# The expert list of a sparse layer made by partitions, clears and first weights ahead of the first inputs, and ten matmuls on ones

## The chip, the cores and the metric

The kernel runs on one core of one Trainium2 chip. The metric is the device time of one execution in microseconds (us). The core has TensorE (PE in the rows; its weight loads are PEld), VectorE (DVE), ScalarE (ACT), GpSimd (POOL) and SyncE (SP, which here issues all DMAs).

## The reference, cut to what matters

Two transformer blocks over 256 tokens of width 2048 in fp32. The change lies in the first block's mixture of experts, `hier_moe`: each token picks one of 4 groups and, in it, its 2 best of 8 experts; the output sums the chosen experts with their weights.

```python
g_sel = jnp.argmax(pg, axis=-1)
top_p, top_i = lax.top_k(pe, EXPERT_TOPK)
top_w = top_p / jnp.sum(top_p, axis=-1, keepdims=True) * p_g[:, None]
eid = g_sel[:, None] * EXPERTS_PER_GROUP + top_i
for e in range(N_EXPERTS):
    a = jax.nn.silu(ht @ w1[e]) * (ht @ w3[e])
    y = y + combine[:, e:e + 1] * (a @ w2[e]).astype(jnp.float32)
```

## The kernel before

The program has three parts on every engine. Part A (`run(0, A)`) is the attention block up to the routing. Then comes the expert loop, and `run(1, BC)` computes the second block's two layers. Within A and BC each engine walks a list of steps written out by hand (`order_a`, `order_bc`); a step waits for the steps of other engines that it needs through semaphores that count finished steps. SP streams the weights of A and BC through landing slots.

**The end of part A.** After the last projection, VectorE makes the logits, finds group and experts (`top`), and TensorE counts with five small matmuls (`cum`, lines 1355 to 1359) how many tokens go to each expert and which place each token has. VectorE then runs the steps `place` (lines 2178 to 2199), `pick`, `list` and `weights`.

- `place`: tokens are grouped into tiles of CAP = 32 places, each tile for one expert. `incl` is the running number of tiles per expert, the same 32 numbers on all 128 partitions.
- `pick` (lines 2201 to 2206): builds the 0/1 matrix `SG` that gathers the tokens of tile 0, sets `pick_ready`, and clears `AT`, `H1T`, `H3T` and `SL1`.
- `list` (lines 2208 to 2212): for each tile i, the expert is the number of entries of `incl` that are at most i. It compares 48 x 32 elements on each partition (constants `tile` hold 0 to 47), reduces them to 48 numbers and converts these, with the number of tiles, to integers in `sti`.
- `weights` (lines 2171 to 2175): the two routing weights of each token.

On TensorE `gather(0)` (line 1411) waits for `pick_ready`, ScalarE copies the result (line 1746), `gather_t(0)` (line 1419) transposes it and sets `gt_full`. All engines then load the number of tiles from `sti` (VectorE at line 2297).

**Before the loop, VectorE** runs `inputs(0)` (lines 2326 and 2330), which waits for `gt_full`, scales and shifts the gathered tokens into `XG` and sets `xg_ready`; then four clears (lines 2335 to 2338) and `weigh(0, True)` (lines 2309 to 2315), the output weights of tile 0.

**The loop** runs once per tile (32 here, one expert each). A tile has 12 weight slots of 1 MB: 4 of w1, 4 of w3, 4 of w2, in `ring`. The 12 slots of tile 0 are loaded during the end of part A (line 1019). A later load of slot s (line 1032) waits until TensorE has used that slot in the tile before (`w_used`), and needs the expert number from `sti`. TensorE, per tile: for each of slots 0 to 7 the products of `XG` with the slot (line 1447, in fours side by side in the array), each followed by `scatter(s)` (line 1433), which adds the previous tile's output back to the tokens; then the gather and transposes of the next tile, and slots 8 to 11 (line 1471). `scatter(0)` waits for `oe_ready`, which VectorE sets at the top of its loop with line 2342. So the order on VectorE is `inputs(0)`, clears, `weigh(0)`, line 2342.

```python
            with pe.Fori(0, tiles) as i:
                pe.wait_ge(moe["xg_ready"], i + 1)
                ...
                    mm.then_inc(moe["w_used"], 1)
                    if s == 0:
                        pe.wait_ge(moe["oe_ready"], i + 1)
                    ...
                    scatter(s).then_inc(moe["y_full"], 1)
```

Of the kernel before, what the change touches and what calls it, by code (L numbers as in the profile page):

```python
# [19 lines left out]
ALU = mybir.AluOpType  # L20
ACT = mybir.ActivationFunctionType
AX = mybir.AxisListType
# [4 lines left out]
P = 128  # L27
D = 2048
S = 256
# [38 lines left out]
def _const_cols():  # L68
    at = 0
    for name, n in (("ident", 128), ("tri", 128), ("rot1", 128), ("rot2", 128), ("rot3", 128),  # L70
                    ("cos1", 256), ("sin1", 256), ("cos2", 256), ("sin2", 256), ("cos3", 256),
                    ("sin3", 256), ("causal", 512), ("band", 256), ("icount", 64), ("slot", 128),
                    ("group", 4), ("rev", 8), ("tile", 48), ("cap", 8)):
        CONST[name] = (at, n)
        at += n
    return at
# [5 lines left out]
def constants():  # L82

    t = np.zeros((P, NCONST), np.float32)

    def put(name, a):
        lo, n = CONST[name]
        t[:, lo:lo + n] = np.asarray(a, np.float32).reshape(P, n)

    p = np.arange(P)  # L90
    put("ident", np.eye(P))
    put("tri", p[:, None] < p[None, :])
    pos = np.arange(S, dtype=np.float32)
    for n, (head, rd, theta) in enumerate(((128, 32, 500000.0), (64, 16, 500000.0), (64, 64, 10000.0))):
        half = rd // 2
        rot = np.zeros((P, P))
        cos, sin = np.ones((P, S)), np.zeros((P, S))
        j = np.arange(half, dtype=np.float32)
        if n < 2:
            inv = np.float32(theta) ** (-(j * np.float32(2.0)) / np.float32(rd))  # L100
        else:
            inv = np.float32(theta) ** (-j / np.float32(half))
        ang = (pos[None, :] * inv.astype(np.float32)[:, None]).astype(np.float32)
        for b in range(0, P, head):
            for q in range(half):
                rot[b + half + q, b + q] = -1.0
                rot[b + q, b + half + q] = 1.0
                for r in (b + q, b + half + q):
                    cos[r], sin[r] = np.cos(ang[q]), np.sin(ang[q])
        put(f"rot{n + 1}", rot)  # L110
        put(f"cos{n + 1}", cos)
        put(f"sin{n + 1}", sin)
    q = p[:, None, None] + P * np.arange(NT)[None, :, None]
    k = np.arange(S)[None, None, :]
    put("causal", np.where(k <= q, 0.0, NEG))
    put("band", np.where((k <= q) & (q - k < 128), 0.0, NEG)[:, 1])
    tok = np.arange(16)
    put("icount", np.broadcast_to(np.stack([1.0 / np.minimum(tok + 1, w) for w in POOL_WINDOWS])[None], (P, 4, 16)))
    put("slot", np.broadcast_to(np.tile(np.arange(CAP), P // CAP)[None], (P, P)))
    put("group", (p[:, None] // CAP) == np.arange(P // CAP)[None])  # L120
    put("rev", np.broadcast_to(np.arange(8, 0, -1)[None], (P, 8)))
    put("tile", np.broadcast_to(np.arange(48)[None], (P, 48)))
    put("cap", np.broadcast_to(CAP * np.arange(8)[None], (P, 8)))
    return t

# [252 lines left out]
def order_a():  # L378
# [205 lines left out]
    o.add("pe", "cum")  # L584
    o.misc.append(("cum",))
    o.add("dve", "place")
    o.add("dve", "pick")
    o.add("dve", "list")
    o.add("dve", "weights")
# [203 lines left out]
def program(nc, t):  # L793
    with ExitStack() as ctx:
# [175 lines left out]
        slotp = rt[:, 1024:1088].rearrange("p (t n) -> p t n", t=NT)  # L970
        tmp2 = rt[:, 1088:1216].rearrange("p (k t n) -> p k t n", k=2, t=NT)
        eid = rt[:, 1216:1280]
        cmp48 = rt[:, 1536:3072].rearrange("p (i e) -> p i e", e=32)

        def M_of(tt):
            return MM[:, tt, :]
# [67 lines left out]
        def _(pe):  # L1044
# [126 lines left out]
                            mm = pe.matmul(bank[:, 0:S], w[:, kk, :], h[:, rows[kk], :], start=(z == 0 and i == 0), stop=stop)  # L1171
                mm.then_inc(done[k]["pe"], 1)

            READ = {"adaT": "adaT", "wiT": "wi", "ssx": "ssx", "nrm": "nrm", "rot": "rot", "cum": "place", "ssum": "ssum", "rcol": "rcol", "dn": "dn", "bvT": "bvT", "qss": "qrms"}
            FIRST_SS = (("wb", KD - 1), ("cq", 0), ("ckv", 0), ("wc", KD - 1))
            LAST = {"cq": 5, "ckv": 3}

            def run(k, o):
# [20 lines left out]
                for step in o.steps["pe"]:  # L1199
# [134 lines left out]
                    elif what == "qss":  # L1334
                        n = step[1]
                        if n == 0:
                            misc_free(("qss",))
                        needs(k, "act", o, "evac", ("q", n))
                        for tt in range(NT):
                            mm = pe.matmul(psM[:, 8 * tt + n:8 * tt + n + 1], W(aSQ + n % 2)[:, 0, P * tt:P * tt + P], ones[:, 0:1],  # L1340
                                           start=True, stop=True, skip_group_check=True)
                    elif what == "pmm":
                        g, dc = step[1]
                        needs(k, "dve", o, "pool", g, 1)
                        if (g, dc) == (0, 0):
                            pe.wait_ge(aux_in, 32)
                        bank = bank_of(step)
                        for c in range(2):
                            mm = pe.matmul(bank[:, 0:S], PW[:, g, c, P * dc:P * dc + P], pooled(g)[:, c, :],
                                           start=(c == 0), stop=(c == 1))  # L1350
                    elif what == "cum":
                        misc_free(step)
                        needs(k, "dve", o, "top")
                        tri = K("tri")
                        pe.matmul(psM[:, 0:32], tri, M_of(0), start=True, stop=True)
                        pe.matmul(psM[:, 32:64], ones[:, :], M_of(0), start=True, stop=False)
                        pe.matmul(psM[:, 32:64], tri, M_of(1), start=False, stop=True)
                        pe.matmul(psM[:, 64:96], ones[:, :], M_of(0), start=True, stop=False)
                        mm = pe.matmul(psM[:, 64:96], ones[:, :], M_of(1), start=False, stop=True)
                    elif what == "h2t":  # L1360
                        tt, q = step[1]
                        bank = bank_of(step)
                        needs(k, "dve", o, "res", ("wo", KD - 1))
                        for c in range(4):
                            mm = pe.transpose(bank[:, P * c:P * c + P], X[:, 4 * q + c, P * tt:P * tt + P], ident)
                    elif what == "lgate":
                        n = step[1]
                        if n == 0:
                            pe.wait_ge(aux_in, 48)
                        needs(k, "dve", o, "conv", n)  # L1370
                        if n % 2:
                            bank = bank_of(step)
                        else:
                            bank = psM[:, :]
                            if n:
                                needs(k, "act", o, "evac", ("lgate", n - 2))
                            else:
                                needs(k, "dve", o, "rcol")
                        for g in range(2):
                            mm = pe.matmul(bank[:, S * g:S * g + S], GW[:, g, n, :], W(bY + n)[:, 0, :],  # L1380
                                           start=True, stop=True)
                    elif what == "dn":
                        p = step[1]
                        misc_free(step)
                        needs(k, "act", o, "dsq", p)
                        mm = pe.matmul(psM[:, :], ones[:, :], W(cDS, 2)[:, :, :], start=True, stop=True)
                    else:
                        raise AssertionError(step)
# [379 lines left out]
        def _(dve):  # L1768
# [32 lines left out]
            def run(k, o):  # L1801
# [89 lines left out]
                for step in o.steps["dve"]:  # L1891
# [308 lines left out]
                    elif what == "pick":  # L2200
# [3 lines left out]
                        dve.memset(H1T, 0.0).then_inc(moe["ht_full"], 1)  # L2204
                        dve.memset(H3T, 0.0).then_inc(moe["h_copied"], 1)
                        ins = dve.memset(SL1, 0.0)
                    elif what == "list":
                        then(dve.tensor_tensor(cmp48, incl[:, None, :].to_broadcast([P, 48, 32]),
                                               K("tile")[:, :, None].to_broadcast([P, 48, 32]), ALU.is_le))
                        dve.tensor_copy(eid[:, 48:49], incl[:, 31:32])  # L2210
                        then(dve.tensor_reduce(eid[:, 0:48], cmp48, AX.X, ALU.add))
                        ins = dve.tensor_copy(sti[:, 0:49], eid[:, 0:49])
                    elif what == "softplus0":

                        then(dve.tensor_scalar(tsp[:, 16:24], C("lam"), -1.0, None, ALU.mult))
# [114 lines left out]
                dve.tensor_tensor(XG, XG, sh2.rearrange("p (n c) -> p c n", c=4)[:, :, :, None].to_broadcast([P, 4, 4, CAP]),  # L2330
                                  ALU.add).then_inc(moe["xg_ready"], 1)

            inputs(0)
            dve.wait_ge(done[0]["act"], A.at["act"][("gt2rows",)])
            dve.memset(bankO, 0.0).then_inc(moe["w_used"], SLOTS)
            dve.memset(SJ[:, 0:2, :], 0.0).then_inc(moe["scj_ready"], 1)
            dve.memset(SJ[:, 2:4, :], 0.0).then_inc(moe["y_added"], 2)
            dve.memset(ST, 0.0).then_inc(moe["sct_copied"], 1)
            weigh(0, True)
            with dve.Fori(0, tiles) as i:  # L2340
                dve.wait_ge(moe["w_used"], i * SLOTS + SLOTS)
                dve.tensor_tensor(OE, bankO, GB, ALU.mult).then_inc(moe["oe_ready"], 1)  # L2342
# [159 lines left out]
```

## Time and profile before

| what | us |
|---|---|
| median of 3 runs (lowest, highest) | 2376.13 (2370.96, 2379.33) |
| the profiled execution, whole time | 2377.56 |
| its span, first to last instruction | 2375.3 |
| mean granted TensorE clock, share of full speed | 0.974 |
| busy: TensorE / VectorE / ScalarE / GpSimd | 2087.5 / 1257.6 / 858.0 / 32.6 |
| DMA, all loads and stores | 695.44 MB, mean 293 GB/s |

The span lies inside the whole time; 2.3 us lie around it. A busy TensorE is not TensorE at its peak: its instructions are pipelined. A matmul in fp32 shows as two instructions (two passes). A clock of 1.00 is 2.4 GHz, 0.50 is 1.2 GHz.

### The profile page before, as it was taken

Reading aid. Unit: us, or ns where it says so; the run is one execution under the profiler, and the core shown is the slowest. Engines: PE = TensorE matmul, PEld = TensorE weight load, DVE = VectorE, ACT = ScalarE, POOL = GpSimd, SP = SyncE. Lnnn points to the kernel's source line nnn. Section 1 sums busy time; section 2 is a strip of 40 time slices with the busy share of each in tenths; the row PEclk is TensorE's granted clock in tenths of the full one; section 3 lists DMA queues with packets and bytes.
Section 4 is the critical chain, followed back from the end, with each engine's and each line's share of the span. In section 5 each row is a group of like instructions: output and inputs, shape, how many; then the busy total and the mean of one; then the engine's idle time right before and its main releaser. Section 6 shows DMA issues by size and latency. Waiting matters only on the chain.

```text
span 2375.3 us, 38332 instructions
## 1 busy us (share of the span) xinstructions
PE 2087.5 (88%) x14512; PEld 1354.4 (57%) x14512; DVE 1257.6 (53%) x2281; ACT 858.0 (36%) x1308; POOL 32.6 (1%) x32
## 2 busy tenths in 40 slices
PE   6899999979988888888888888999998999998997
PEld 2687767752222222222222222998888999997887
DVE  3455566454444444444444445558855554477655
ACT  3343344431111111111111113447854544466543
POOL 0000000000000000000000001011100000000000
PEclk9999999999999999999999999999999999999999
DMA  9998977889999999999999999463445355543442
GB/s 364 377 342 297 305 266 260 291 318 367 422 422 422 422 422 422 422 422 422 422 422 422 422 422 392 151 212 123 137 151 169 125 186 182 177 147 100 136 137 93
DMA packets 135046, 695.44 MB, mean 293 GB/s; under 512 B 14992, under 2 KB 15120, under 8 KB 85264
## 3 DMA queue, kind: packets, MB, share of 16 engines
q1 hardware_dynamic: 134928, 693.81, 76.9%
q8 instruction: 81, 1.33, 0.2%
q14 instruction: 37, 0.30, 0.0%
HBM read 691.66 MB, written 2.10 MB: 292 GB/s over the span
## 4 chain that ended last, share of the span: by engine, by line
PE 48%; DMA 34%; DVE 9%; ACT 4%; issue 2%; SPq 2%; DVEq 0%; ACTq 0%
PE acc L1171 33%; DMA ring<-in_w 30%; DMA land<-in_stream_a 3%; PE psO L1223 3%; PE psS L1447 3%; PE acc L1168 3%; DVE WL L1914 2%; ACT WH L1606 1%; SPq L1032 1%; DMA land<-in_stream_bc 1%; PE psM L1433 1%; PE acc L1433 1%; ACT SB L1691 1%; PE psT L1107 1%; PE psO L1115 0%
## 5 line engine op out<-in xcount | busy, mean ns | idle before, releaser
L1171 PE MATMUL acc<-HH,WH 128*128 128x256 f32 x2408 | 707.4, 294 | 24.6 <-DVE HL L1940 9.9
L1171 PE MATMUL acc<-HH,WL 128*128 128x256 f32 x2408 | 689.2, 286 | 0.0
L1171 PE MATMUL acc<-HL,WH 128*128 128x256 f32 x2408 | 688.7, 286 | 0.0
L1914 DVE TENSOR_TENSOR WL<-land,WH 128x1024 fp32r<-128x1024 f32 (+2 forms) x346 | 416.3, 1205 | 413.9 <-ACT WH L1606 410.0
L1171 PEld LDWEIGHTS acc<-HH,WH 128*128 128x128 f32 x2408 | 470.1, 195 | 49.9 <-issue 11.6
L1171 PEld LDWEIGHTS acc<-HH,WL 128*128 128x128 f32 x2408 | 470.3, 195 | 1.9 <-issue 1.0
L1171 PEld LDWEIGHTS acc<-HL,WH 128*128 128x128 f32 x2408 | 469.9, 195 | 0.0
L1606 ACT ACTIVATE WH<-land 128x1024 fp32r<-128x1024 f32 (+2 forms) x350 | 362.4, 1037 | 224.6 <-PE acc L1171 179.1
L1447 PE MATMUL psS<-ring,low 128*32 128x512 f32 x2048 | 276.5, 612 | 106.6 <-DMA ring<-in_w 103.5
L1447 PEld LDWEIGHTS psS<-ring,low 128*32 128x32 f32 x2048 | 40.8, 108 | 319.7 <-DMA ring<-in_w 285.1
L1756 ACT ACT_TABLE_LOAD x32 | 41.1, 1283 | 456.8 <-PE psS L1447 456.8
L2320 DVE TENSOR_TENSOR X<-acc,X 128x512 f32<-128x512 f32 x128 | 88.6, 692 | 220.6 <-PE acc L1433 220.6
L2320 DVE TENSOR_TENSOR X<-psM,X 128x512 f32<-128x512 f32 x128 | 88.6, 692 | 217.3 <-PE psM L1433 217.3
L1471 PE MATMUL psO<-ring,SB 128*32 128x512 f32 x1024 | 122.3, 598 | 46.6 <-DVE SB L2354 35.8
L1433 PE MATMUL psM<-low 128*128 128x512 f32 x264 | 153.1, 662 | 7.0 <-DVE low L2342 4.5
L1433 PE MATMUL acc<-low 128*128 128x512 f32 x264 | 150.0, 650 | 1.6 <-DVE X L2070 1.6
L1756 ACT ACTIVATE low<-psS 128x512 f32<-128x512 f32 x64 | 38.2, 597 | 247.4 <-PE psS L1447 247.0
L1223 PE MATMUL psO<-land,high_a 128*32 128x512 f32 x672 | 96.1, 648 | 33.7 <-DMA land<-in_stream_a 32.1
L1433 PEld LDWEIGHTS psM<-low 128*128 128x128 f32 x264 | 40.2, 192 | 120.8 <-DVE X L2320 80.5
L1433 PEld LDWEIGHTS acc<-low 128*128 128x128 f32 x264 | 39.7, 189 | 113.3 <-DVE X L2320 106.6
L1471 PEld LDWEIGHTS psO<-ring,SB 128*32 128x32 f32 x1024 | 27.1, 109 | 120.3 <-DVE SB L2354 43.4
L1411 PE MATMUL acc<-low,SB 128*32 128x512 f32 x528 | 65.2, 612 | 4.7 <-DVE SB L1790 4.7
(357 smaller groups left out, 2107.9 us busy)
## 6 DMA issues: line engine op xcount, KB each, us to landing
ring<-in_w SPq DMA_DIRECT2D x384, 1024.0 KB, 26.5
land<-in_stream_a SPq DMA_DIRECT2D x284, 512.0 KB, 7.4
land<-in_stream_bc SPq DMA_DIRECT2D x246, 512.0 KB, 3.9
land<-in_stream_bc SPq DMA_DIRECT2D x12, 384.0 KB, 3.2
X<-in_xT SPq DMA_DIRECT2D x1, 2048.0 KB, 14.7
out<-low SPq DMA_DIRECT2D x4, 512.0 KB, 2.6
cst<-in_const SPq DMA_DIRECT2D x1, 1538.0 KB, 10.1
low<-in_w_pool SPq DMA_DIRECT2D x1, 1024.0 KB, 8.3
```

What stands on the lines that cost most here:

```text
L1032: sp.dma_start(ring[:, s, :], src[bass.ds(e, 1), s % 4, :, :].rearrange("e p n -> (e p) n")).then_inc(tile_in[s], 16)
L1168: mm = pe.matmul(bank[:, S * tt:S * tt + S], h[:, rows[kk], P * tt:P * tt + P], w[:, kk, :], start=(z == 0 and i == 0 and tt == 0), stop=s ...
L1171: mm = pe.matmul(bank[:, 0:S], w[:, kk, :], h[:, rows[kk], :], start=(z == 0 and i == 0), stop=stop)
L1223: mm = pe.matmul(bank[CAP * c:CAP * c + CAP, :], cB[:, 4 * q + c, :], w[c // 2][:, c % 2, :], start=(q == 0), stop=(q == 3), tile_position ...
L1411: mm = pe.matmul(bG[CAP * n:CAP * n + CAP, :], SG[:, tt, :], H2[:, tt, 512 * n:512 * n + 512], start=(tt == 0), stop=(tt == NT - 1), tile_ ...
L1433: return pe.matmul(ybank[m % 2], OE[:, P * c:P * c + P], SJ[:, 2 * half:2 * half + 2, :], start=True, stop=True)
L1447: mm = pe.matmul(bH[s // 4][CAP * c:CAP * c + CAP, :], XG[:, k % 4, k // 4, :], ring[:, s, 512 * c:512 * c + 512], start=(s % 4 == 0), sto ...
L1471: mm = pe.matmul(bW2[CAP * c:CAP * c + CAP, :], AT[:, s - 8, :], ring[:, s, 512 * c:512 * c + 512], start=(s == 8), stop=(s == 11), tile_p ...
L1606: ins = act.activation(wh, src, ACT.Copy)
L1756: act.activation(HS[:, b, :], bankS[b], ACT.Copy).then_inc(moe["h_copied"], 1)
L1914: ins = dve.tensor_tensor(wl, src, wh, ALU.subtract)
L2320: dve.tensor_tensor(moe_out(m), ybank[m % 2].rearrange("p (a s) -> p a s", a=2), moe_out(m), ALU.add)\
```

## The change

- The constant `tile` (48 columns) goes; `row` (1 column, the partition's number) comes.
- A new VectorE step `before`, between `place` and `pick`: partition p compares the 32 entries of `incl` with p and sums the result, so partition p holds the expert of tile p.
- A new TensorE step `keep_busy`, right behind `cum`: ten matmuls of `ones` (128x128) with `X[:, 0, :]` (128x256) into a bank of `psS`; nobody reads the result.
- A new TensorE step `beforeT`, behind `keep_busy` and before the gather: one matmul that turns the column of 128 numbers into a row of 48 on one partition. It waits for `before`.
- The step `list` becomes two copies on one partition: the number of tiles, and the 48 numbers out of PSUM. It waits for `beforeT`.
- `inputs(0)` moves behind the clears and `weigh(0, True)`.

```diff
-                    ("group", 4), ("rev", 8), ("tile", 48), ("cap", 8)):
+                    ("group", 4), ("rev", 8), ("row", 1), ("cap", 8)):
...
     o.add("dve", "place")
+    o.add("pe", "keep_busy")
+    o.add("dve", "before")
+    o.add("pe", "beforeT")
+    o.misc.append(("beforeT",))
     o.add("dve", "pick")
     o.add("dve", "list")
...
+                    elif what == "keep_busy":
+                        for _ in range(10):
+                            mm = pe.matmul(bankS[1][:, 0:S], ones[:, :], X[:, 0, :], start=True, stop=True)
+                    elif what == "beforeT":
+                        misc_free(step)
+                        needs(k, "dve", o, "before")
+                        mm = pe.matmul(psM[0:1, 0:48], eid[:, 0:1], ident[:, 0:48], start=True, stop=True)
...
+                    elif what == "before":
+                        then(dve.tensor_scalar(cmp8[:, 0:4, :].rearrange("p e c -> p (e c)"), incl, K("row"), None, ALU.is_le))
+                        ins = dve.tensor_reduce(eid[:, 0:1], cmp8[:, 0:4, :].rearrange("p e c -> p (e c)"), AX.X, ALU.add)
                     elif what == "list":
-                        then(dve.tensor_tensor(cmp48, incl[:, None, :].to_broadcast([P, 48, 32]),
-                                               K("tile")[:, :, None].to_broadcast([P, 48, 32]), ALU.is_le))
-                        dve.tensor_copy(eid[:, 48:49], incl[:, 31:32])
-                        then(dve.tensor_reduce(eid[:, 0:48], cmp48, AX.X, ALU.add))
-                        ins = dve.tensor_copy(sti[:, 0:49], eid[:, 0:49])
+                        needs("pe", "beforeT")
+                        dve.tensor_copy(sti[0:1, 48:49], incl[0:1, 31:32])
+                        ins = dve.tensor_copy(sti[0:1, 0:48], psM[0:1, 0:48])
...
-            inputs(0)
             dve.wait_ge(done[0]["act"], A.at["act"][("gt2rows",)])
             dve.memset(bankO, 0.0).then_inc(moe["w_used"], SLOTS)
             dve.memset(SJ[:, 0:2, :], 0.0).then_inc(moe["scj_ready"], 1)
             dve.memset(SJ[:, 2:4, :], 0.0).then_inc(moe["y_added"], 2)
             dve.memset(ST, 0.0).then_inc(moe["sct_copied"], 1)
             weigh(0, True)
+            inputs(0)
```

## Rows read from the trace of the kernel before

**Rows 1.** The page, the span in 40 equal slices: what the DMAs moved.

```profile
GB/s 364 377 342 297 305 266 260 291 318 367 422 422 422 422 422 422 422 422 422 422 422 422 422 422 392 151 212 123 137 151 169 125 186 182 177 147 100 136 137 93
```

**Rows 2.** The chain that ended last: shares by line, and one late piece (start, us).

```profile
PE acc L1171 33%; DMA ring<-in_w 30%; DMA land<-in_stream_a 3%; PE psO L1223 3%; PE psS L1447 3%; PE acc L1168 3%; DVE WL L1914 2%; ACT WH L1606 1%; SPq L1032 1%; DMA land<-in_stream_bc 1%; PE psM L1433 1%; PE acc L1433 1%; ACT SB L1691 1%; PE psT L1107 1%; PE psO L1115 0%
...
1420.61 28.44 DMA ring<-in_w
```

**Rows 3.** The chain in order of time, 519 to 542 us: start us, us, what.

```profile
519.05 0.24 PE psM L1359 x2
...
522.02 0.36 DVE small L2199 x2
...
522.66 0.30 DVE SB L1786
...
524.44 1.77 DVE high_a L2208
...
528.08 0.20 DVE sti L2212
...
530.23 0.70 DVE low L2326
...
531.75 0.48 DVE psO L2335
...
534.97 0.06 DVE SB L2315
...
535.18 0.70 DVE low L2342
...
536.00 2.07 PE psM L1433 x2
538.07 1.87 PE psS L1447 x8
539.94 1.73 PE acc L1433 x2
541.67 1.00 PE psS L1447 x8
```

**Rows 4.** The timeline around the first gather: start us, us, engine, line, operation.

```profile
523.99 3.64 PE L1411 MATMUL acc<-low,SB 128*32 128x512 f32 x16 [4.71 <-DVE SB L1790]
...
527.74 0.60 ACT L1746 ACTIVATE low<-acc 128x512 f32<-128x512 f32 x1 [8.12 <-PE acc L1411]
...
528.39 0.66 PE L1419 MATMUL acc<-cst,low 128*128 128x128 f32 x4 [0.77 <-ACT low L1746]
...
530.96 0.69 DVE L2330 TENSOR_TENSOR low<-low,ada 128x512 f32<-128x512 f32 x1
...
531.88 1.94 PE L1447 MATMUL psS<-ring,low 128*32 128x512 f32 x8 [2.83 <-DVE low L2330]
```

**Rows 5.** Stretches: us, busy us by engine, then granted clock, DMA share, GB/s.

```profile
520.70:524.00 3.30, 0.01 (x2) 0.04 (x4) 3.02 (x17) 0.00 (x0) 0.00 (x0) 0.51 1.01 427
524.00:527.50 3.50, 3.50 (x16) 0.63 (x16) 3.43 (x6) 0.00 (x0) 0.00 (x0) 0.50 1.02 426
527.50:530.96 3.46, 0.78 (x8) 0.42 (x4) 2.25 (x9) 0.60 (x1) 0.00 (x0) 0.98 0.97 400
...
536.00:541.20 5.20, 5.20 (x12) 1.20 (x12) 1.62 (x6) 0.00 (x0) 0.00 (x0) 0.50 0.47 173
...
531.00:534.60 3.60, 1.94 (x8) 0.21 (x8) 3.31 (x10) 0.00 (x0) 0.00 (x0) 0.50 0.02 9
...
538.20:540.90 2.70, 2.70 (x10) 0.51 (x3) 0.60 (x1) 0.00 (x0) 0.00 (x0) 0.50 0.02 9
...
560.00:563.00 3.00, 3.00 (x32) 0.73 (x24) 2.73 (x11) 0.00 (x0) 0.00 (x0) 1.00 0.83 268
```

**Rows 6.** The timeline: passes of 128x256 matmuls, at full and at half clock.

```profile
204.91 1.89 PE L1349 MATMUL acc<-SB,low 128*128 128x256 f32 x8
...
1502.10 2.08 PE L1291 MATMUL psM<-high_bc,ones 128*128 128x256 f32 x4 [4.74 <-DVE high_bc L2079]
```

More of the change, by code:

```diff
@@ L121, in constants @@
     put("rev", np.broadcast_to(np.arange(8, 0, -1)[None], (P, 8)))
-    put("tile", np.broadcast_to(np.arange(48)[None], (P, 48)))
+    put("row", p[:, None])
     put("cap", np.broadcast_to(CAP * np.arange(8)[None], (P, 8)))
@@ L972, in program @@
         eid = rt[:, 1216:1280]
-        cmp48 = rt[:, 1536:3072].rearrange("p (i e) -> p i e", e=32)
         def M_of(tt):
@@ L1172, in product @@
                 mm.then_inc(done[k]["pe"], 1)
-            READ = {"adaT": "adaT", "wiT": "wi", "ssx": "ssx", "nrm": "nrm", "rot": "rot", "cum": "place", "ssum": "ssum", "rcol": "rcol", "dn": "dn", "bvT": "bvT", "qss": "qrms"}
+            READ = {"adaT": "adaT", "wiT": "wi", "ssx": "ssx", "nrm": "nrm", "rot": "rot", "cum": "place", "ssum": "ssum", "rcol": "rcol", "dn": "dn", "bvT": "bvT", "qss": "qrms", "beforeT": "list"}
             FIRST_SS = (("wb", KD - 1), ("cq", 0), ("ckv", 0), ("wc", KD - 1))
```

## The prediction

> **What bounds the kernel now.** I read the page's slices first. From the 11th to the 24th slice, some 830 us, the DMAs move 422 GB/s without a dip [rows 1]: the expert loop is bound by its weights. The chain of waits agrees: 30% of it are loads into `ring`, and one still ends the chain at 1449 us [rows 2]. So what counts at the start of the loop is when that unbroken stream begins; what happens later only follows it.
>
> Next I read the chain in order of time from the routing on. It is VectorE alone from 519.4 to 535.9 us: `place` to 522.37, `pick` from there, `list` from 524.44 to 528.28, `weights` and the load of the number of tiles to 530.23, `inputs(0)`, the clears, `weigh(0)` to 535.03, and line 2342 to 535.88; then TensorE's `scatter(0)` and slot 1 [rows 3]. The timeline shows what lies beside it: the gather from 523.99 (3.64 us), its copy and its transposes done at 529.05, `XG` ready at 531.65, and TensorE at slot 0 from 531.88 [rows 4].
>
> Last, the stretches: the DMAs stand still from 531.0 to 534.6 and from 538.2 to 540.9, and lose another 0.17 x 3.0 = 0.5 us from 560 to 563 [rows 5]. The first gap ends when slot 0 is used and loaded anew; the second when slot 1 is, whose use ends at 539.94 [rows 3]. Only the idle time of these gaps, 3.6 + 2.7 + 0.5 = 6.8 us, can be won.
>
> **The change part by part.**
>
> *`before`.* Two instructions of 32 elements ahead of `pick`. The nearest to the compare is line 1786, 32 elements with per-partition operands, 0.30 us; for the reduction half of line 2199's pair, 0.18 us [rows 3]. With two waits of about 0.03 us: +0.53 us. Bounds: 0.40 (both at 0.18 and little waiting) to 0.65.
>
> *`list`.* It took 528.28 - 524.44 = 3.84 us. Two copies on one partition remain; line 2212's 0.20 us [rows 3] is the nearest for each, and the first may overlap: 0.38 us. Saved 3.46, bounds 3.4 to 3.65, if `beforeT` is done by then.
>
> *`keep_busy` and `beforeT`.* TensorE is free from 519.29, the end of `cum` [rows 3]. Ten matmuls are 20 passes. At full clock 8 such passes took 1.89 us [rows 6], so 20 take 4.7 and end at 524.0; `beforeT`, two short passes like the last pair of `cum` (0.24 us), at 524.25. VectorE reaches `list` at 524.44 + 0.53 = 524.97: hidden, with 0.7 us to spare. The gather can start at 524.5, so it isn't delayed either. It may run at full clock, about half of 3.64 us, but that buys nothing: even at half clock it ends at 528.2, and with 0.1 us of waits, copy and transposes (0.60 and 0.66) [rows 4] at 529.5, while VectorE comes to `inputs(0)` only at 530.6 (below).
>
> *The move of `inputs(0)`.* The clears and `weigh(0)` take 535.03 - 531.75 = 3.28 us [rows 3] and now stand before `inputs(0)`. They held up `scatter(0)`; now they hold up `XG`. Queued behind them are `inputs(0)`, on which TensorE's first slot waits, and line 2342. So `XG` is ready at 531.65 + 0.53 - 3.46 + 3.35 (3.28 and the gaps around) = 532.07, that is 0.4 us later than before, and `inputs(0)` starts 1.42 us earlier, at 530.6. Line 2342 follows at once and ends at 532.07 + 0.12 + 0.70 = 532.9, against 535.88: 3.0 us earlier.
>
> *TensorE.* Slot 0 starts at 532.07 + 0.23 = 532.3 (the 0.23 as from 531.65 to 531.88). At half clock its eight passes hold TensorE 1.87 us, so `scatter(0)` starts at 534.2 and not at 536.0; it is now limited by slot 0 and no longer by VectorE. Then 2.07 and 1.87 us: slot 1 would be used at 538.1, 1.8 us earlier [rows 3]. The clock moves this. It was at 1.2 GHz when the loop began, and rose to 2.4 GHz 5.2 us after TensorE had begun its unbroken work at 536.0; behind the gather's start at 523.99 it rose after 3.6 us [rows 5]. In the new order unbroken work begins at 532.3. With 5.2 us it rises at 537.5, slot 1 is used at 537.8 (-2.1 us), and slot 2 begins at 538.85 (`scatter(1)` at half of 2.07) against 541.67: -2.8 us. With 3.6 us: 537.1 and -3.6 us. If the clock rises no earlier than before (541.2), slot 1 is used at 538.1, and little more than 1.0 us is left behind the rise. I take 5.2, the same kind of work.
>
> *DMA.* Slot 0's new load moves 0.4 us back, to 535.0 to 538.6. Slot 1's begins about 0.95 us after its use (before, 539.94 to 540.9): 538.75, against 540.9, so 2.15 us earlier. From there on the stream is all but full; the 0.5 us lost at 560 to 563, where slot 8's use was late, can be won too, since TensorE is 2.8 us earlier there. Together 2.15 to 2.65; I take 2.4. Bounds: 1.0 (clock late) to 2.8 (slot 1's load right behind slot 0's, plus the 0.5).
>
> *The rest.* 47 columns fewer of constants are 24 KB of 695 MB: nothing. The loads for tile 1 need `sti`, ready 3 us before slot 0 is used.
>
> **Sum.** +0.53 - 3.46 + 3.35 = +0.4 on `XG`; -3.0 on line 2342; -2.1 on slot 1; -2.4 on the stream and the end. The profiled execution would take 2377.56 - 2.4 = 2375.2; it lies 1.4 us over the median, so the forecast is 2376.13 - 2.4 = **2373.7 us**, 0.1% less. The three runs spread over 8.4 us, and about 0.3% (7.1 us) is what a measurement of this kernel can tell from no change.
>
> **The rivals.**
>
> *B. The clock is up when the loop starts.* TensorE works from 518 to about 527.9 almost without a pause in the new order. Then slot 0 would end at 533.3, `scatter(0)` at 534.35, slot 1 at 535.4; slot 1's load would follow slot 0's, done about 537.6, without a gap: 540.9 - 537.6 = 3.3, with the 0.5 some 3.8 us: 2372.3. Against it: TensorE waits 4.4 us (527.9 to 532.3) for `XG`, and in the trace the clock fell by 520.7 after `cum`'s end at 519.29, and by 531.0 after the transposes' end at 529.05 [rows 3, 4, 5]. The Trainium skill, in "TensorE: Matmul & The Clock Gate", "Loop structure matters more than you think", says the same: a long wait between bursts of matmuls brings the lower clock, and the next burst runs on it. By that rule the ten matmuls are wasted (-2.4); without it they give -3.8.
>
> *C. The earlier start is lost.* If the first tiles' transfers were already late for another reason, 0.0: 2376.1. For it: the stream runs 900 us more, and TensorE needs data from it all that time. Against: the DMAs idle exactly until slot 1 is used. The Trainium skill, in "Perfetto Trace Analysis", "Identifying the Most-Contended Engine", would have one work on the engine with the highest occupancy; VectorE is not it here, and by that rule alone nothing moves.
>
> *D. Slower: `list` waits for the ten matmuls.* `beforeT` stands behind them on TensorE, and VectorE's whole chain behind `list`. At half clock four such passes took 2.08 us [rows 6]; 20 take 10.4, `beforeT` ends at 529.9, `list` comes 4.9 us late, `XG` at 537.0, slot 1 is used at 543.0: 3.1 us later than before, 2379.2. It decides when the ten last longer than 524.97 - 519.29 - 0.24 = 5.4 us; each us more goes onto the path. Against it: the matmuls follow `cum` directly, and the clock was still up then; it had fallen only in the idle stretch behind it [rows 5].
>
> **How the numbers follow.** Forecast 0.55, B 0.15, C 0.15, D 0.10; 0.05 for what I don't see. The forecast's own bounds give 2373.3 to 2375.1. The runs of one kernel lie up to 5.2 below and 3.2 above their median; so 2373.7 - 5.2 = 2368.5 and 2376.1 + 3.2 = 2379.3 hold the forecast and C whole, and most of B and D: 2368.5 to 2379.5. No case alone passes 7.1 us. Only the spread on top of the forecast or B passes -7.1: 0.12; D's +3.1 with a high run: 0.06; the rest, 0.82, within.
>
> **What the profile after would show.** `list` under 0.5 us and VectorE unbroken from `place` to line 2342; `XG` ready within 0.5 us of 531.65 and line 2342 done near 532.9; the ten matmuls over by 524.3; the second gap of the DMAs gone and the first still 3.5 to 4 us; clock 0.5 at slot 0. The prediction is wrong if `list` waits for TensorE, if the clock is up at slot 0, or if the stream's end does not follow its start.

## The result, and the profile after

| | before | after |
|---|---|---|
| median of 7 runs, us (lowest, highest) | 2375.29 (2370.96, 2379.64) | 2359.76 (2356.49, 2369.59) |
| profiled execution / its span, us | 2377.56 / 2375.3 | 2358.78 / 2356.5 |
| clock of that execution | 0.974 | 0.981 |
| GpSimd / ScalarE / VectorE busy, us | 32.6 / 858.0 / 1257.6 | 32.4 / 857.6 / 1254.1 |

The ratio is 0.9941, 95% interval 0.9928 to 0.9954: 14 us faster, where 2.4 was forecast and 2368.5 was the low end of the range. Before asking which step of the change did it, one has to see in which stretch the time went. The page's slices after the change:

```profile
GB/s 360 381 345 297 310 274 247 305 324 394 427 428 428 427 427 428 427 427 427 428 427 427 428 428 341 195 184 125 140 151 155 142 180 183 176 141 103 140 135 92
```

The expert loop, 422 GB/s in every slice before [rows 1], runs at 427 to 428. A sum about the first 20 us of the loop can't contain that.

The chain in order of time gives three lengths (start us, us, what):

```profile
513.95 0.24 PE psM L1362 x2
...
527.25 1.94 PE psS L1457 x8
529.19 2.01 PE psM L1443 x2
531.20 1.73 PE psS L1457 x8
532.93 1.06 PE acc L1443 x2
533.99 1.00 PE psS L1457 x8
...
1402.40 28.04 DMA ring<-in_w
```

- Up to the end of the counting matmuls: 514.19, before 519.29 [rows 3]: 5.1 us less, ahead of every step that the change touches.
- From there to the last load of `ring`: 1430.44 - 514.19 = 916.25, before 1449.05 - 519.29 = 929.76 [rows 2, 3]: 13.5 us less.
- From there to the end of the span: 926.1 and 926.2. Nothing.

The loop's start is where the prediction spoke. The timeline (start us, us, engine, line, operation):

```profile
514.01 4.56 PE L1365 MATMUL psS<-X,ones 128*128 128x256 f32 x20
...
517.29 0.24 DVE L2218 TENSOR_SCALAR high_a<-high_a,cst 128x32 f32<-128x32 f32 x1
517.56 0.18 DVE L2219 TENSOR_REDUCE high_a<-high_a 128x1 f32<-128x32 f32 x1
...
518.50 0.25 PE L1369 MATMUL psM<-cst,high_a 128*1 128x48 f32 x2
...
519.37 1.92 PE L1421 MATMUL acc<-low,SB 128*32 128x512 f32 x16 [0.62 <-DVE SB L1800]
...
519.82 0.14 DVE L2222 CAST sti<-high_a 1x1 int32<-1x1 f32 x1
519.89 0.18 DVE L2223 CAST sti<-psM 1x48 int32<-1x48 f32 x1
...
522.06 0.66 PE L1429 MATMUL acc<-cst,low 128*128 128x128 f32 x4 [0.77 <-ACT low L1756]
...
526.33 0.69 DVE L2341 TENSOR_TENSOR low<-low,ada 128x512 f32<-128x512 f32 x1
526.94 0.68 DVE L2353 TENSOR_TENSOR low<-psO,SB 128x512 f32<-128x512 f32 x1
```

Counted from the end of the counting matmuls, `XG` is ready at 12.8 us (before 12.4, predicted +0.4), line 2353 (before 2342) is done at 13.4 (16.6, predicted -3.0), slot 1 is used at 18.7 (20.65, predicted -2.1) and slot 2 begins at 19.8 (22.4, predicted -2.8). `list` takes 0.25 us and does not wait; the ten matmuls take 4.56 us (4.7 estimated). The stretches show the DMAs (us, busy us by engine, clock, DMA share, GB/s):

```profile
525.60:530.00 4.40, 2.75 (x9) 0.71 (x10) 3.04 (x9) 0.00 (x0) 0.00 (x0) 0.53 0.03 13
533.40:534.00 0.60, 0.60 (x6) 0.09 (x8) 0.00 (x0) 0.00 (x0) 0.00 (x0) 1.00 0.11 41
...
700.00:1300.00 600.00, 496.56 (x2904) 131.25 (x2900) 261.35 (x587) 101.83 (x145) 0.00 (x0) 1.00 1.01 428
```

The second idle stretch shrank from 2.7 to 0.6 us, the first grew from 3.6 to 4.4 [rows 5]. So at its own place the change did what was forecast: on the engines to within 0.3 us, while the first idle stretch came out 0.4 us longer than forecast (3.5 to 4) and the second did not quite vanish. The 11 us more come from a faster stream, 600 us and more of it, with no instruction of it changed.

**What could make the stream faster.** The change also takes 47 columns of 4 bytes out of `cst`, a constant that lies in SBUF ahead of the arena, the block that holds `ring` and the landing slots. By the program's allocations the arena begins at byte 111552 of each partition before, 192 past a multiple of 256, and at 111360 after, a multiple of 256. In the trace's DMA records the 8 KB packets of the loop (700 to 1400 us) took 313.7 ns on average before, from 309 to 326; after the change every one of some 36,500 took 309.

My theory is the place of the arena. Its rivals: the steps of the change, by the phases that they give stream and TensorE; and the shorter constant tensor in HBM, which may move the weights behind it.

### The profile page after: what moved, and what is told of

It reads as the page before. It is cut to its first block, busy times and chain, and to the rows that moved or that the text cites. A ratio compares the mean times of both kernels' runs of the same rounds, so it can differ in the third digit from the quotient of the medians.

```text
span 2356.5 us, 38378 instructions
## 1 busy us (share of the span) xinstructions
PE 2081.6 (88%) x14534; PEld 1353.8 (57%) x14534; DVE 1254.1 (53%) x2281; ACT 857.6 (36%) x1308; POOL 32.4 (1%) x32
## 4 chain that ended last, share of the span: by engine, by line
PE 49%; DMA 34%; DVE 9%; ACT 4%; SPq 3%; issue 2%; DVEq 0%; ACTq 0%
PE acc L1174 33%; DMA ring<-in_w 30%; DMA land<-in_stream_a 3%; PE psO L1226 3%; PE psS L1457 3%; PE acc L1171 3%; DVE WL L1924 2%; SPq L1035 2%; ACT WH L1616 1%; DMA land<-in_stream_bc 1%; PE psM L1443 1%; PE acc L1443 1%; ACT SB L1701 1%; PE psT L1110 1%; PE psO L1118 0%
```

## The experiments

The ratios are to the kernel before on the same chip. "XG", "slot 1" and "last load" in the table at the end of this section are us from the end of the counting matmuls to `XG` ready, to the end of slot 1's use, and to the end of the last load of `ring` in the chain.

**Only the arena moved.** The kernel before, and one line:

```diff
+        sb("pad", [P, 16])
         arena_at = (nc.sbuf_base + 31) // 32 * 32
```

> The kernel before, with one unused 64-byte row per partition allocated ahead of the arena that holds the weight ring and the landing slots, so that the arena starts at a multiple of 256 bytes of the partition (before: 192 bytes past one; with the whole change: at one). No step, instruction or wait differs. Theory 1 (place of the arena): the change's 47 constant columns moved the arena, and the weight loads became faster by this alone: packets of 8 KB take 309 ns and not 313.7, the expert loop's stream moves 427 GB/s and not 422, some 12 us are won in the loop, a few more in part A, 2360 to 2363 us in all; the loop's start keeps its gaps. Theory 2 (the steps of the change, by their effect on the phases of stream and TensorE): nothing moves, 2375 us, 422 GB/s. Theory 3 (the constant tensor in HBM is shorter and the weights lie elsewhere in HBM): nothing moves either, 2375 us.

Measured: 2364.27 us (5 runs), ratio 0.9949 (0.9934 to 0.9964). The packets take 309 ns, every one, and the stretch reads:

```profile
700.00:1300.00 600.00, 497.09 (x2894) 130.18 (x2896) 261.16 (x585) 100.79 (x143) 0.00 (x0) 1.00 1.01 427
```

An unused 64 bytes win 12 of the 14 us, and `XG` and slot 1 stand where they stood before (12.4 and 20.65). The two rivals, which wanted 2375 us, fall.

**The change, with the arena where it was.** The same line with 48 floats, in the changed kernel.

> The changed kernel, with one unused 192-byte row per partition ahead of the arena, so that the arena is at the very address that it had before the change. Steps, constants and their tensor in HBM are those of the change. Theory 1 (place of the arena): the stream is back at 422 GB/s and only the loop's start is won, 2.4 us as predicted (1.0 to 2.8): 2373 us. Theories 2 and 3 (steps; HBM): it stays at 2360 us and 427 GB/s.

Measured: 2374.12 us (11 runs), ratio 0.9990 (0.9981 to 0.9999); packets 313.8 ns.

```profile
700.00:1300.00 600.00, 493.28 (x2860) 129.15 (x2860) 258.90 (x582) 100.29 (x142) 0.00 (x0) 0.99 1.01 422
```

All steps of the change are in, the constants in HBM are the short ones, and the gain of the stream is gone. What is left, 2.4 us by the ratio, is the size that was forecast for the steps; but the interval reaches from 0.2 to 4.5 us, so by this time alone the match could be luck.

**Other distances.** 32 floats, and 8 floats, in the same place of the changed kernel: the arena starts 128, and 32, past a multiple of 256.

> The changed kernel, with 128 unused bytes ahead of the arena, which then starts 128 bytes past a multiple of 256. Theory 1a (the arena must start at a multiple of 256): packets of 8 KB take longer than 309 ns, as before the change, 2370 to 2373 us. Theory 1b (a multiple of 128 is enough): 309 ns, 427 GB/s, 2360 us. Theories 2 and 3: 2360 us too, and then the run before this one tells 1b from them.

Measured: 2372.68 us (12 runs), ratio 0.9993 (0.9981 to 1.0004), packets 313.7 ns.

> The changed kernel with 32 unused bytes ahead of the arena, which then starts 32 bytes past a multiple of 256. If every start off a multiple of 256 costs the same (one more piece at the end of each 8 KB row), packets take 313.7 ns as at 128 and 192 past one, 422 GB/s, 2373 us. If the cost goes with the distance from the multiple, it is smaller or larger than at 128 and 192: packets between 309 and 313 ns, or over 314.

Measured: 2377.33 us (10 runs), ratio 1.0006 (0.9992 to 1.0019), packets 314.5 ns.

```profile
700.00:1300.00 600.00, 492.53 (x2850) 128.70 (x2849) 258.34 (x581) 98.78 (x140) 0.00 (x0) 0.99 1.01 421
```

A multiple of 128 is not enough (theory 1b falls), and 32, 128 and 192 bytes off cost nearly the same, 1.8, 1.5 and 1.5% of a packet. The packets of the last run are over 314 ns, which its expectation had put down as a sign that the cost goes with the distance; yet the shortest distance costs the most, so it does not grow with it. The Trainium skill, in "DMA: Bandwidth & Descriptors", "How a descriptor splits into AXI transactions", says that a descriptor is cut into transactions at multiples of 256 bytes and that one which starts off such a multiple pays for the piece ahead of it. It says so of bytes that are fetched; what moved here is the place that is written, of which it states nothing. The direction agrees. An estimate by its count of beats (256 for 8 KB, and 1, 4 or 6 more for the piece ahead) would be 0.4%, 1.6% and 2.3% at 32, 128 and 192; the packets show 1.8%, 1.5% and 1.5%, so the measurement decides against the size and the order. The mechanism inside the DMA is not shown by these runs; that the place of the destination decides is.

**Without the ten matmuls.** The line that adds the step is left out.

```diff
-    o.add("pe", "keep_busy")
```

> The changed kernel without the ten matmuls on ones. My reading of the trace: they lie beside VectorE's chain and buy nothing; the gather takes 3.6 us at half clock and not 1.9, and is still over before VectorE needs it, XG is ready at the same distance from the end of the counting matmuls (12.8 us) within 0.1, and the time is that of the change within 1 us, 2360 us. Rival: they keep the clock up for the loop's start or delay the list; then 1 to 2 us slower or faster.

Measured: 2361.07 us (5 runs), ratio 0.9939 (0.9924 to 0.9955), `XG` at 12.8 and slot 1 at 18.9: the same. In the changed kernel they buy nothing.

**Only the move of `inputs(0)`,** on the kernel with the 64 bytes.

> The kernel before with the 64 unused bytes that put the arena at a multiple of 256, and of the change's steps only the move of inputs(0) behind the clears and weigh(0). By my sum the move alone costs: XG is ready 3.35 us later, slot 0 is used 3.3 us later, slot 1 at 21.7 us after the end of the counting matmuls and not 20.65; so about 1 us slower than the same kernel without the move: 2365 us. Rival (the move is what gains, because scatter(0) no longer waits for line 2342): slot 1 is used earlier than 20.65 us after the count, 2362 us.

Measured: 2366.11 us (5 runs), ratio 0.9956 (0.9941 to 0.9971). `XG` comes at 15.9, slot 1 at 21.9 (21.7 expected; 20.65 without the move). By the times, 1.8 us over the kernel with the 64 bytes alone, the difference is within their intervals; by the trace the move alone costs.

**Only the list,** the changed kernel without the ten matmuls and without the move.

> The changed kernel without the move of inputs(0) and without the ten matmuls: only the list made by partitions. By my sum XG is ready 0.53 - 3.46 = 2.9 us earlier than before against the end of the counting matmuls, line 2342 too, so slot 1 is used at 17.7 us after it (before 20.65, the whole change 18.75) and slot 0 at 9.7 (before 12.6): both idle stretches of the DMAs move 2.9 us, the first shrinks by as much. 1 us faster than the whole change: 2359 us. Rival (the move carries the gain): 2362 us.

Measured: 2361.68 us (6 runs), ratio 0.9942 (0.9927 to 0.9957). Here my sum failed: `XG` came at 12.2, not 9.5, and slot 1 at 20.5, not 17.7. The timeline shows why:

```profile
519.89 3.64 PE L1420 MATMUL acc<-low,SB 128*32 128x512 f32 x16 [1.16 <-DVE SB L1799]
...
523.65 0.60 ACT L1755 ACTIVATE low<-acc 128x512 f32<-128x512 f32 x1 [7.69 <-PE acc L1420]
524.30 1.11 PE L1428 MATMUL acc<-cst,low 128*128 128x128 f32 x4 [0.77 <-ACT low L1755]
525.45 0.69 DVE L2336 TENSOR_TENSOR low<-acc,small 128x512 f32<-128x512 f32 x1 [3.86 <-PE acc L1428]
```

With the list short, VectorE waits 3.9 us for the transposes: the gather at half clock, its copy and they end last. Shortening `list` alone gives 0.2 us of `XG`.

**Clears ahead of `place`.** From these two runs a better order follows: the clears move from behind the gather to where VectorE waits for the count, and `inputs(0)` goes ahead of `weigh(0)` again. Of the diff, the lines that go from the clears' old place are left out here.

```diff
                     elif what == "place":
+                        needs("act", "gt2rows")
+                        dve.memset(bankO, 0.0).then_inc(moe["w_used"], SLOTS)
+                        dve.memset(W(mSJ, 2), 0.0).then_inc(moe["scj_ready"], 1)
+                        dve.memset(W(mSJ + 2, 2), 0.0).then_inc(moe["y_added"], 2)
+                        dve.memset(W(mST), 0.0).then_inc(moe["sct_copied"], 1)
                         needs("pe", "cum")
...
+            inputs(0)
             weigh(0, True)
-            inputs(0)
```

> The changed kernel with the four clears of the loop's first tile made on VectorE while it waits for the counting matmuls, ahead of place, and inputs(0) ahead of weigh(0) again. VectorE idles 1.56 us there, the clears take 1.75, so about 0.3 us are added to the path at place and 1.8 taken behind inputs(0). XG is then ready 9.7 us after the end of the count (whole change 12.8), line 2342 done at 12.0 (13.6), slot 1 used at 16 to 17 (18.75): 2 to 3 us faster than the whole change, 2357 us, if the loads' unbroken stream follows TensorE's first two slots; no faster than 2360 us if it does not. With TensorE idle for only some 2 us between the transposes and slot 0 the clock may also stay at 2.4 GHz, which would bring slot 1 to 14 to 15 us.

Measured: 2360.03 us (5 runs), ratio 0.9933 (0.9919 to 0.9947); `XG` at 10.5 (9.7 expected), slot 1 at 17.0, the last load at 912.5, 3.7 us ahead of the change. The trace shows the gain up to there; the 2357 us that were expected did not come, and the times can't tell 0.9933 from 0.9941. The clock, which might have stayed up, did not: it was 1.00 until slot 0 began, 1.8 us behind the transposes, 0.69 over slot 0, and 0.52 in the 6 us after it.

> The kernel of the run before without the ten matmuls. With the clears gone from behind the gather, its end counts: at half clock it ends 1.8 us later, the transposes 2 us later, and inputs(0), which VectorE reaches about 7.9 us after the end of the count, waits for them till about 9.7: XG 1.5 to 2 us later than with the ten matmuls, 2358 to 2359 us. So the ten matmuls would be worth something only in this order. Rival: nothing, the same time as with them.

Measured: 2360.60 us (6 runs), ratio 0.9940 (0.9926 to 0.9955); `XG` at 12.6 and not 10.5, slot 1 at 18.8. The timelines of the two, first with the ten matmuls, then without:

```profile
524.49 1.92 PE L1421 MATMUL acc<-low,SB 128*32 128x512 f32 x16 [1.11 <-DVE SB L1800]
```

```profile
522.26 3.64 PE L1420 MATMUL acc<-low,SB 128*32 128x512 f32 x16 [1.16 <-DVE SB L1799]
```

Behind the ten matmuls the gather takes 1.92 us, at a granted clock of 1.00; behind a pause it takes 3.64 us, at 0.50, as it did before [rows 4, 5]. It runs nearly twice as fast, and where the gather ends last the ten matmuls are worth 2.1 us of `XG`. In the times (2358 to 2359 us expected) the 0.6 us between the two runs is no difference.

**Twenty matmuls** in the changed kernel, the price of rival D.

> The changed kernel with twenty matmuls on ones instead of ten. The ten took 4.56 us behind the count, so twenty take 9.1 us, the row of experts is made at about 9.4 us after the end of the count, and list, which VectorE otherwise reaches 5.8 us after it, waits 3.5 us: XG at 16.5 us after the count (whole change 13.0), slot 0 at 16.7, and the time 2 to 3 us over that of the change, 2362 to 2363 us. This is the price of my fourth rival (the list waits for the matmuls). Rival: other waits hide it, 2360 us.

Measured: 2363.31 us (4 runs), ratio 0.9950 (0.9932 to 0.9968).

```profile
514.98 8.88 PE L1365 MATMUL psS<-X,ones 128*128 128x256 f32 x40
...
523.79 0.20 PE L1369 MATMUL psM<-cst,high_a 128*1 128x48 f32 x1
...
524.14 0.14 DVE L2222 CAST sti<-high_a 1x1 int32<-1x1 f32 x1 [3.37 <-PE psM L1369]
```

The list waits 3.4 us (3.5 expected), `XG` comes at 16.2 (16.5 expected) and slot 1 3.5 us later than in the change. The mechanism of rival D is real; ten matmuls are too few for it.

| kernel | arena past 256 | XG | slot 1 | last load | median, us |
|---|---|---|---|---|---|
| before | 192 | 12.4 | 20.65 | 929.8 | 2375.29 |
| change, 192 unused bytes | 192 | 12.8 | 18.9 | 925.5 | 2374.12 |
| change, 128 unused bytes | 128 | 12.8 | 18.5 | 927.3 | 2372.68 |
| change, 32 unused bytes | 32 | 12.8 | 18.8 | 929.2 | 2377.33 |
| before, 64 unused bytes | 0 | 12.4 | 20.65 | 917.3 | 2364.27 |
| only the move | 0 | 15.9 | 21.9 | 919.3 | 2366.11 |
| only the list | 0 | 12.2 | 20.5 | 915.7 | 2361.68 |
| change | 0 | 12.8 | 18.7 | 916.25 | 2359.76 |
| change without the ten | 0 | 12.8 | 18.9 | 915.6 | 2361.07 |
| change with twenty | 0 | 16.2 | 22.2 | 917.1 | 2363.31 |
| early clears | 0 | 10.5 | 17.0 | 912.5 | 2360.03 |
| early clears without the ten | 0 | 12.6 | 18.8 | 914.9 | 2360.60 |

The medians come from several chips, on which the kernel before took 2374.46 to 2375.48 us.

"Last load" is the load of slot 3 of the last tile in every kernel. From the start of the ninth tile on TensorE to the end of that load, all eight kernels on a multiple of 256 take 684.3 us, whatever their steps; those 128 and 192 bytes off take 693.4 to 693.5, the one 32 bytes off 695.7. So over the last 23 tiles the place alone sets the time, and what the steps do is done within the first eight.

## Why the prediction was wrong

**The step that failed** is the one called *The rest*: "47 columns fewer of constants are 24 KB of 695 MB: nothing". It weighed the columns as bytes to load. They are also 188 bytes of every partition ahead of the arena, 192 with the allocations' step of 32, and taking them out put the arena on a multiple of 256. That alone is worth 12 us (ratio 0.9949 with nothing else changed); with the arena off a multiple again, the three placements leave 2.4, 1.7 and -1.4 us of the change's 14 by their ratios (the last with packets 0.8 ns longer, which over 830 us is an estimated 2 us). The stream runs 1.5% faster by packet, and the profile before gave the length on which to apply it, 830 us at 422 GB/s. The sentence that only the idle time of the gaps "can be won" failed with it: it took those 422 GB/s as given. All rows of before have one placement, so none of them could have priced another; but that the arena would move could be counted.

**The steps at the loop's start were right.** `XG` +0.5 (predicted +0.4), line 2342 -3.2 (-3.0), slot 1 -1.9 (-2.1), slot 2 -2.6 (-2.8); the clock at 1.2 GHz at slot 0 and up 5.4 us after unbroken work began (5.2 taken):

```profile
527.25:532.70 5.45, 5.45 (x18) 0.91 (x18) 2.12 (x7) 0.00 (x0) 0.00 (x0) 0.50 0.40 137
532.90:536.00 3.10, 3.10 (x20) 0.74 (x17) 0.69 (x1) 0.00 (x0) 0.00 (x0) 1.00 0.77 254
```

What it gives in the end, 2.4 us by the sum, is less sure. To the last load the change shows 1.0 us less than the kernel with the 64 bytes, and off a multiple of 256 it shows 4.3, 2.5 and 0.6 less than before; the three ratios there are 0.9990, 0.9993 and 1.0006. That fits 2.4 and 1 alike. The idle time of the DMAs, which the sum was about, can be compared more closely: by the trace's DMA records (packets of 2 KB and more), the 16 engines stand idle for 8.3 us between 11 and 60 us after the count in the kernel with the 64 bytes and for 6.4 in the change, 1.9 less; with the arena at 192 it is 8.2 before and 5.6 with the steps, 2.6 less. The prediction had 2.15 to 2.65.

**What each step of the change is worth.** Singly, the list gives 0.2 us of `XG` and 0.2 of slot 1, because the gather's chain ends just behind; the move costs 1.2 of slot 1; the ten matmuls give nothing in the changed kernel. Together, slot 1 gains 1.9: the move takes `inputs(0)` off the gather's end, and the short list pays for the clears. My sum added the terms and was right for the whole, but it named no second chain for the list alone; there the run contradicted it by 2.7 us.

**The rivals.** B fell: the clock was down at slot 0, 0.50 in the row above. The rule of the Trainium skill that matmuls behind a long wait run on the lower clock ("TensorE: Matmul & The Clock Gate", "Loop structure matters more than you think") agrees with this row in kind: here the wait was 4.5 us, for VectorE. C is not borne out where the DMAs' idle time is looked at, which shrank by 1.9 and 2.6 us; how much of that reaches the last load (1.0 and 4.3) and the whole time stays unsure. D did not happen; its price at twenty matmuls was 3.4 us of waiting.

**Open.** The 5.1 us ahead of the count. Over all profiles its end lies at 514.2 to 519.7 us in eight kernels with the arena on a multiple of 256, and at 514.3 to 525.0 in four off it. The landing slots lie in the same arena, but the ranges overlap, so these runs don't settle whether part A gains too. Its 4 KB packets (20 to 480 us) don't either: 84 to 85% of them take exactly 159 ns on a multiple of 256, and 69 to 78% off it, but the means overlap, 182.4 to 185.4 and 182.7 to 184.7 ns.

## What to carry to other kernels

An edit that changes the size of any buffer moves all that is allocated behind it. Before forecasting it, work out where the buffers that the large loads write will start, before and after; where a stretch is bound by loads, try a start at a multiple of 256 bytes first, since it costs one unused row (shown here for rows of 8 KB in one kernel). And when a measured gain is far larger than the sum, split the time by stretches before looking for a better story about the steps: here a rate that had changed over the whole loop pointed away from the steps at its start, and one run with an unused row settled it.

A chain that is shortened shows the next one. Cutting 3.5 us of `list` gave 0.2 us until the gather was made faster or taken out of the way as well.

## What the runs showed of the hardware

- 8 KB packets into SBUF took 309 ns each, in all eight kernels with the destination's block at a multiple of 256 bytes, and 313.7 to 314.5 ns on average at 32, 128 or 192 past one; the stream ran at 427 to 428 against 421 to 422 GB/s, which is some 12 us from the count to the last load (917.3 against 929.8).
- The cost did not grow with the distance from the multiple: 32 bytes off cost 1.8% of a packet, 128 and 192 cost 1.5%. No other distances were tried.
- The same gather took 1.92 us behind the ten matmuls, at a granted clock of 1.00, and 3.64 us at 0.50 where TensorE had been all but idle for 4.7 to 5.7 us.
